# Stick-breaking attention: the soft plus of a sample as the logarithm of a sigmoid, in the step of the preceding sample's weights

## The diff under test

Ln(1 + Exp(z)) becomes -Ln(Sigmoid(-z)): VectorE hands on -min(z, 40), ScalarE takes Sigmoid and then Ln, and VectorE turns the sign as it takes the maximum with z. In the plan the soft plus of sample b goes from step 15b/2 to the step of the weights of sample b - 1, and the triangle to the step after it; weights, values and column keep their steps. Within the step, ScalarE does the sigmoid of the soft plus, the Exp of the weights and the Ln, ahead of the prompt's sigmoids; the weights' Exp stood near the end of the step before.

```diff
@@ -2359,8 +2359,10 @@
 
     for b in range(NS):
         first = 15 * b // 2
-        at(first, ("soft", b))
-        at(first + 1, ("tri", b))
+        soft = 15 * (b - 1) // 2 + 2 if b else 0
+        at(soft, ("soft", b))
+        at(soft + 1, ("tri", b))
+        at(first + 2, ("weights", b))
         for n in range(PAGES // 2):
             at(first + 3 + 6 * n // (PAGES // 2), ("values", b, n))
         at(first + 9, ("column", b))
@@ -2426,7 +2428,7 @@
 
         with phase(nc, ("z", 2), ("z_read", 2), ("broken", 2), ("scanned", 2), ("att", 2), ("t_made", 2), ("t_free", 2), ("pv", 2),
                    "out_taken", ("z_in", 2), ("v_in", VR), "v_used",
-                   "pv_kept", "dve", "cz", "cexp", "clog", "csoft", "ctot", "carg", "catt") as (s, block):
+                   "pv_kept", "dve", "cz", "csig", "clog", "csoft", "ctot", "carg", "catt") as (s, block):
 
             def made(eng, key):
                 eng.wait_ge(s.t_made[turn[key] % 2], turn[key] // 2 + 1)
@@ -2488,11 +2490,11 @@
                     Zh = z.rearrange("p (h n) -> p h n", n=PAGES)
                     dve.wait_ge(s.z_in[b % 2], 16 * (b // 2 + 1))
                     link(dve.tensor_tensor(Zh, Zh, g.sbb[:, :].unsqueeze(2).to_broadcast([P, SBH, PAGES]), ALU.add))
-                    dve.tensor_scalar(L[:, :], z, 40.0, None, ALU.min).then_inc(s.cz, 1)
+                    dve.tensor_scalar(L[:, :], z, 40.0, -1.0, ALU.min, ALU.mult).then_inc(s.cz, 1)
 
                 def soft_second(b):
                     dve.wait_ge(s.clog, b + 1)
-                    dve.tensor_tensor(L[:, :], L[:, :], Z[:, b % 2, :], ALU.max).then_inc(s.csoft, 1)
+                    dve.scalar_tensor_tensor(L[:, :], L[:, :], -1.0, Z[:, b % 2, :], ALU.mult, ALU.max).then_inc(s.csoft, 1)
 
                 def soft_third(b):
                     z = Z[:, b % 2, :]
@@ -2556,9 +2558,15 @@
                 for step in steps:
                     for _, b in planned(step, "soft"):
                         act.wait_ge(s.cz, b + 1)
-                        act.activation(L[:, :], L[:, :], ACT.Exp).then_inc(s.cexp, 1)
-                        act.wait_ge(s.cexp, b + 1)
-                        act.activation(L[:, :], L[:, :], ACT.Ln, bias=g.ones[:, 0:1]).then_inc(s.clog, 1)
+                        act.activation(L[:, :], L[:, :], ACT.Sigmoid).then_inc(s.csig, 1)
+                    for _, b in planned(step, "weights"):
+                        act.wait_ge(s.carg, b + 1)
+                        if b >= 2:
+                            act.wait_ge(s.v_used, (b - 1) * PAGES // 2)
+                        act.activation(att[:, b % 2, 0:512], Z[:, b % 2, :], ACT.Exp).then_inc(s.catt, 1)
+                    for _, b in planned(step, "soft"):
+                        act.wait_ge(s.csig, b + 1)
+                        act.activation(L[:, :], L[:, :], ACT.Ln).then_inc(s.clog, 1)
                     if 0 <= step + 1 < ND:
                         read_logits(step + 1)
                     for _, b in planned(step, "tri"):
@@ -2574,11 +2582,6 @@
                         take_turned(step)
                     if 0 <= step - 1 < ND and (step - 1) % 4 == 3:
                         take_out(step - 1)
-                    for _, b in planned(step - 1, "tri"):
-                        act.wait_ge(s.carg, b + 1)
-                        if b >= 2:
-                            act.wait_ge(s.v_used, (b - 1) * PAGES // 2)
-                        act.activation(att[:, b % 2, 0:512], Z[:, b % 2, :], ACT.Exp).then_inc(s.catt, 1)
                     for _, b in planned(step, "column"):
                         act.wait_ge(s.v_used, (b + 1) * PAGES // 2)
                         act.activation(pvk[:, :], ps[:, PV, :], ACT.Copy).then_inc(s.pv_kept, 1)
```

## The program it belongs to

```python
z = einsum('bqhd,bkhd->bhqk', q, k) * SB_HD ** -0.5 + bias
log_1m = where(mask, log_sigmoid(-z), 0.0)
after = cumsum(log_1m, axis=3, reverse=True) - log_1m
att = where(mask, exp(log_sigmoid(z) + after), 0.0)
o = einsum('bhqk,bkhd->bqhd', att, v)
```

## Baseline

| | |
|---|---|
| time, median of 3 runs | 4147.72 us (4143.46 to 4150.68) |
| profiled execution | 4144.74 us, its span 4143.0 us |
| granted TensorE clock, mean | 0.922 |
| TensorE (PE) busy | 3615.7 us, 87% |
| VectorE (DVE) busy | 1837.0 us, 44% |
| ScalarE (ACT) busy | 1022.0 us, 25% |
| GpSimd (POOL) busy | 1152.3 us, 28% |

### Its profile

The page is one execution under the profiler, slowest core; times in us unless marked ns, Lnnn a source line. Parts: engine busy times, 40 slices in busy tenths (PEclk is TensorE's granted clock), DMA queues, the critical chain, the costliest instruction groups (busy, mean ns, idle before and its releaser), DMA issues. The chain is left out here.

```text
span 4143.0 us, 65339 instructions
## 1 busy us (share of the span) xinstructions
PE 3615.7 (87%) x27310; PEld 3033.2 (73%) x27310; DVE 1837.0 (44%) x1988; ACT 1022.0 (25%) x1512; POOL 1152.3 (28%) x647
## 2 busy tenths in 40 slices
PE   7981776788887799999989996889988889999998
PEld 7981664578665388888879993444486689999998
DVE  3119555452351377777772115666623531111112
ACT  3013222211341211111112114555523431111111
POOL 2225221022112277778762100000021142222221
PEclk9995778889998799999999998999999999999999
DMA  3100000002406677777752126768724011111111
GB/s 131 47 24 6 8 5 7 8 5 82 153 23 249 221 247 239 248 241 242 249 179 68 41 74 253 275 251 308 265 82 153 23 44 47 46 49 49 46 46 62
DMA packets 324026, 496.71 MB, mean 120 GB/s; under 512 B 24590, under 2 KB 219419, under 8 KB 323224
## 3 DMA queue, kind: packets, MB, share of 16 engines
q1 hardware_dynamic: 208640, 423.22, 28.8%
q10 hardware_dynamic: 115096, 69.29, 5.6%
HBM read 465.80 MB, written 26.68 MB: 119 GB/s over the span
## 5 line engine op out<-in xcount | busy, mean ns | idle before, releaser
L698 POOL TENSOR_TENSOR w_lo<-w_raw,w_hi 128x1024 fp32r<-128x1024 f32 (+1 forms) x136 | 318.0, 2339 | 884.9 <-ACT w_hi L743 884.8
L386 POOL TENSOR_TENSOR w_lo<-w_raw,w_hi 128x1024 fp32r<-128x1024 f32 (+3 forms) x102 | 200.2, 1972 | 1293.1 <-ACT w_hi L373 819.0
L849 PE MATMUL ps<-h_ffn_hi,w_hi 128*128 128x344 f32 (+1 forms) x1760 | 444.2, 350 | 12.9 <-POOL h_ffn_lo L309 10.6
L849 PE MATMUL ps<-h_ffn_lo,w_hi 128*128 128x344 f32 (+1 forms) x1760 | 442.5, 349 | 0.0
L849 PE MATMUL ps<-h_ffn_hi,w_lo 128*128 128x344 f32 (+1 forms) x1760 | 441.1, 348 | 0.0
L743 ACT ACTIVATE w_hi<-w_raw 128x1024 fp32r<-128x1024 f32 (+1 forms) x136 | 140.9, 1036 | 1212.9 <-PE ps L849 1202.1
L737 POOL TENSOR_TENSOR k_ring<-k_ring,query_rows 128x1024 f32<-128x1024 f32 x160 | 399.2, 2523 | 4.0 <-DMA k_ring<-in_cache_sb_k 4.0
L787 DVE TENSOR_REDUCE cache_logits<-k_ring 128x16 f32<-128x1024 f32 x256 | 307.9, 1220 | 134.6 <-POOL k_ring L737 131.2
L849 PEld LDWEIGHTS ps<-h_ffn_hi,w_hi 128*128 128x128 f32 x1760 | 310.2, 189 | 49.0 <-issue 17.6
L849 PEld LDWEIGHTS ps<-h_ffn_lo,w_hi 128*128 128x128 f32 x1760 | 312.2, 189 | 27.7
L849 PEld LDWEIGHTS ps<-h_ffn_hi,w_lo 128*128 128x128 f32 x1760 | 309.2, 188 | 27.8
(11 more groups left out here) (536 smaller groups left out, 6719.1 us busy)
## 6 DMA issues: line engine op xcount, KB each, us to landing
k_ring<-in_cache_sb_k SPq DMA_DIRECT2D x256, 512.0 KB, 4.4
v_ring<-in_cache_sb_v SPq DMA_DIRECT2D x256, 512.0 KB, 6.3
w_raw<-in_w_ffn_gate ACTq DMA_DIRECT2D x44, 512.0 KB, 5.6
w_raw<-in_w_ffn_up ACTq DMA_DIRECT2D x44, 512.0 KB, 3.9
w_raw<-in_w_ffn_down ACTq DMA_DIRECT2D x40, 512.0 KB, 3.9
w_raw<-in_w_in_ab SPq DMA_DIRECT2D x21, 512.0 KB, 3.8
ahead_w<-in_w_ffn_gate SPq DMA_DIRECT2D x5, 2048.0 KB, 19.9
ahead_w<-in_w_ffn_up SPq DMA_DIRECT2D x5, 2048.0 KB, 20.0
```

The source lines that it names most:

```text
L386: pool.tensor_tensor(W[m % 2].lo[:, ks, :], raw[m % 2][:, ks, :], W[m % 2].hi[:, ks, :].bitcast(F32), ALU.subtract).then_inc(s.w_low, 1)
L698: eng.tensor_tensor(block_of(W[j % 2].lo, j), block_of(raw[j % 2], j), block_of(W[j % 2].hi, j).bitcast(F32), ALU.subtract).then_inc(s.w_l ...
L849: last = pe.matmul(ps[:, (q % slots) * nb + n, 0:w], wp, xp[:, n * w:(n + 1) * w], start=k == 0 and a == 0, stop=k == kt - 1 and a == 2)
```

## Measured

The kernel needs nearly the same time, 0.38% more.

The kernel became slower: 4164.33 us, median of five runs (4161.8 to 4165.87), against 4144.53 us for the kernel before in the same comparison. The ratio is 1.0038, with a 95% interval of 1.0027 to 1.0049, so about 16 us and at least 11. The profiled execution has a span of 4162.6 us, 19.6 us over that of before.

The account below looks back on a forecast made before the run. The prediction took TensorE as nearly full in layer 1's attention, so saved ScalarE work counts only where TensorE waits. Up to 20.3 us won against up to 18 lost gave about 2 us net: 4146 us, range 4130 to 4162.

Parts of the forecast that it names:

- Table loads: ScalarE in layer 1's attention: of 41 loads about 25 stay, 16 x 1.283 = 20.5 us saved, most off the path.
- What was to be won: TensorE's waits in layer 1's attention: triangle matmul 13.4 us and value sums' column matmul 6.9 us, up to 20.3 us won.
- strongest case for a slower kernel: Uncovered steps: the new chain delays the prompt's logits, soft plus wait 28 us against 13, time 4160 us; slower 0.28.
- What was to be lost: Chain ahead of the prompt's sigmoid: 5.8 us where 3.2 stood, 2.6 us more in seven uncovered steps, up to 18 us.
- Steps without value matmuls: Seven attention steps where no value matmuls cover the moved chain on ScalarE; up to 18 us lost there.
- three loads for five: ScalarE, per sample: five table loads before (Exp, Ln, Sigmoid, Exp, Sigmoid), three after (Exp, Ln, Sigmoid).

## Review

### Why the prediction was wrong

The forecast was no visible change: 4146 us, with 4130 to 4162 as the range. The kernel took 4164.33 us, 0.38% more than before.

**The main cause of the measured outcome** is the place of the samples' chain (Sigmoid for the soft plus, Exp for the preceding sample's weights, Ln for the soft plus) at the head of ScalarE's step, ahead of the prompt's sigmoids and the copies of its turned weights. Its first instruction waits for VectorE, 36.7 us in seven steps, and everything behind it in ScalarE's queue waits along. With that chain put behind the prompt's work in the same steps, and formula, plan and all 26 table loads kept, the kernel took 4136.0 us, ratio 0.9963 to the kernel before, where the change has 1.0038: about 31 us between them, twice the loss. TensorE's wait for the copies fell from 36.4 to 8.7 us by it, and the one for the sigmoids from 16.5 to none.

**Table loads, right in number.** The prediction counted 41 loads before and about 25 after; there are 26. It was right, too, that saved ScalarE time is worth only what TensorE waits for: ScalarE lost 19.2 us of loads while the kernel became slower.

**What was to be won, the first step that failed.** The prediction took all of TensorE's waits for the soft plus' triangle matmul and for the value sums as won, 13.4 + 6.9 = 20.3 us. They fell to 11.7 and 2.3, so 6.3 us were won, 14.0 less than forecast. The triangle's wait didn't go away when the chain moved; four waits of it are left at the new place. The prediction's strongest case for a slower kernel let this wait grow to 28 us and gave 4160 us; the direction came true, but by other waits.

**What was to be lost, the second step that failed.** The prediction priced the moved chain by busy time, 5.8 us against the 3.2 us of weights that stood in those steps before, so 2.6 us in seven steps, up to 18 us. It added up instructions and left out what the first of them waits for and who stands behind the last. The wait for VectorE at the head of the chain grew from 14.4 to 36.7 us, and the two waits of TensorE behind it grew by 33.7 us instead of up to 18: for ScalarE's copies from 19.2 to 36.4, for its sigmoids from none to 16.5. With the gain 14.0 us too large and this loss 15.7 us too small, the two terms share the error about evenly. Making VectorE's part of the chain half a step earlier, which left 17.3 of the 36.7 us, brought the kernel to 4148.07 us (ratio 0.9996), about 17 us better than the change: that is what about half of the wait costs.

**Steps without value matmuls.** The prediction blamed the risk on these steps, where TensorE has no value matmuls to go on with. With the chain last in the same steps the kernel was faster than before, so these steps alone cost nothing. But the head of the step alone does not cost much either: with the new formula in the old plan, where the soft plus stands at the head of steps with value matmuls, ScalarE waited 22.5 us for VectorE, more than the 17.3 us above, and TensorE waited 19.2 us for the copies, as before, and never for the sigmoids. With 17.3 us in the new steps it waited 23.6 and 8.7 us. The two kernels differ in the steps and in the chain behind the wait as well (3.8 us there, 5.7 here, with the weights' Exp and its load in it), and no run separates these two: a chain of the same length at the head of the old steps was not tried.

**The formula helps or harms by its place.** Alone, in the old plan, -Ln(Sigmoid(-z)) took 4138.04 us, ratio 0.9974: one load less per sample, about 11 us. The new plan with the old formula took 4154.14 us, 1.0012. Together they would come to about 0.9986 if they added up, but the change measures 1.0038. In a shared step (a sample's soft plus and the preceding sample's weights in one) both formulas need three loads, as the old one's two Exps share one; the old one makes its first load ahead of the wait for VectorE, the new one has nothing to load there and makes all three behind it, 5.7 us against 4.5. In the five shared steps with such a wait that is 6 of the 11 us between the two kernels; the rest is open. The prediction's three loads for five are right, but it put one of the two saved down to the formula, and in the shared step the old formula saves it as well: the new plan has 27 loads with the old formula and 26 with the new one.

**What a load costs.** The Trainium skill (ScalarE: Activation LUTs, section What ACT_TABLE_LOAD costs) gives 1283 ns for the load and adds a drain, 2.66 us in all for every switch. The load agrees to the ns; the drain is not seen here: after the change, a Sigmoid of 0.64 us begins at 2594.87 us, the load behind it at 2595.53, and the Exp at 2596.82, 1.29 us after the load's start. The sums above use the measured 1.283 us.

Left open: how much of the 0.37% by which the kernel with the chain last beats the kernel before comes from the shared step and how much from the order, since the old plan with the chain last was not tried. Nor is it shown that it beats the formula alone in the old plan: the two intervals, 0.9949 to 0.9977 and 0.9963 to 0.9984, overlap. The profiled execution entered the loop 3.4 us later than that of before, which the change doesn't touch; the loop's own 17.6 us fit the ratio.

### What to carry to other kernels

Price work slipped into an engine's in-order queue by what stands behind it, not by its busy time: before moving a chain, look at what its first instruction waits for at the new place, which engine needs the next instruction in that queue, and whether that engine has other work to go on with. Put side work that waits for another engine behind the main loop's reads and copies, and count a table load only if it lies behind the wait; one that is taken ahead of the wait may be free. Two changes that each look right alone, a shorter formula and a shared step, can take away each other's saving, so list the loads of the combined step for both formulas.

### What the runs showed of the hardware

TensorE's granted clock fell after some of its waits. The 16 column matmuls of a sample took 1.96 us behind a wait of 2.00 us in the kernel before, at a granted clock of 0.97 of full speed, the upper of its two levels (2.4 GHz). In the kernel with the chain last they took 3.60 us behind a wait of 4.46 us, at a granted clock of 0.50, the lower level (1.2 GHz). After the change, the matmuls behind the wait of 10.99 us ran at 0.50, too. The granted clock over the step loop (2537 us to its last steps) was 0.93 before, 0.90 after the change and 0.93 with the chain last, so the lower clock goes along with the waits. TensorE's busy time in the stretches of before and after is within 0.8 us, so the loss is not seen there.

Where an Exp is directly followed by a Ln, a load of 1.283 us stands between them, in each of the five kernels here that have such a pair (all but the formula alone in the old plan). The Trainium skill (ScalarE: Activation LUTs, section Table sets: the hidden batching unit) says that one set holds both; no run here shows it in use. With it, as an estimate from that page, the chain would have one load less.
